# Rounded weights ahead of their remainders on TensorE, and a two-part normalised x in the convolutional feed-forwards

**Profile.** The page is one execution under the profiler, slowest core; times in us unless marked ns, Lnnn a source line. Parts: engine busy times, 40 slices in busy tenths (PEclk is TensorE's granted clock), DMA queues, the critical chain, the costliest instruction groups (busy, mean ns, idle before and its releaser), DMA issues.

```text
span 1404.0 us, 29738 instructions
## 1 busy us (share of the span) xinstructions
PE 1380.6 (98%) x10540; PEld 1317.4 (94%) x10540; DVE 1029.3 (73%) x1657; ACT 954.7 (68%) x1645; POOL 409.0 (29%) x412
## 2 busy tenths in 40 slices
PE   9999999999999999999999999999999999999998
PEld 7899999999999999999999899889999989988998
DVE  6867776988748878888578768665488776866557
ACT  5633347655876576557876868657878787756866
POOL 4343001432303333333145027122033402621203
PEclk9999999999999999999999999999999999999999
DMA  5533215555665654556656235555655614665662
GB/s 208 179 106 94 80 32 179 173 173 178 192 198 157 185 184 150 179 168 192 208 153 189 66 120 167 190 187 173 203 151 160 211 45 151 198 191 186 190 191 93
DMA packets 63160, 225.65 MB, mean 161 GB/s; under 512 B 7008, under 2 KB 8416, under 8 KB 63072
## 3 DMA queue, kind: packets, MB, share of 16 engines
q1 hardware_dynamic: 62064, 221.47, 51.7%
q10 hardware_dynamic: 1008, 3.01, 0.6%
HBM read 223.40 MB, written 1.05 MB: 160 GB/s over the span
## 4 chain that ended last, share of the span: by engine, by line
PE 78%; DVE 12%; ACT 4%; issue 4%; DMA 1%; DVEq 0%; SPq 0%; POOL 0%; ACTq 0%
PE bank L442 17%; PE bank L444 17%; PE bank L443 17%; PE bank L606 7%; DVE w_lo L1862 4%; PE bank L607 4%; PE bank L491 1%; ACT w_hi L1198 1%; PE bank L610 1%; DVE x_lo L1890 1%; PE bank L480 1%; PE bank L954 1%; PE bank L952 1%; PE bank L953 1%; DVE cv L2283 1%
## 5 line engine op out<-in xcount | busy, mean ns | idle before, releaser
L442 PE MATMUL bank<-x_hi,w_hi 128*128 128x262 f32 (+6 forms) x1584 | 456.6, 288 | 5.3 <-DVE w_lo L1862 2.5
L444 PE MATMUL bank<-x_hi,w_lo 128*128 128x262 f32 (+6 forms) x1584 | 448.5, 283 | 0.0
L443 PE MATMUL bank<-x_lo,w_hi 128*128 128x262 f32 (+6 forms) x1584 | 448.4, 283 | 0.0
L1862 DVE TENSOR_TENSOR w_lo<-raw,w_hi 128x1024 fp32r<-128x1024 f32 x294 | 378.0, 1300 | 37.8 <-ACT w_hi L1198 31.0
L1198 ACT ACTIVATE w_hi<-raw 128x1024 fp32r<-128x1024 f32 x298 | 312.0, 1051 | 43.0 <-PE bank L444 26.7
L442 PEld LDWEIGHTS bank<-x_hi,w_hi 128*128 128x128 f32 x1584 | 298.8, 189 | 14.8 <-issue 9.8
L443 PEld LDWEIGHTS bank<-x_lo,w_hi 128*128 128x128 f32 x1584 | 299.1, 189 | 0.3
L444 PEld LDWEIGHTS bank<-x_hi,w_lo 128*128 128x128 f32 x1584 | 298.8, 189 | 0.0
L1860 DVE SCALAR_TENSOR_TENSOR w_lo<-raw,negmean,w_hi 128x1024 fp32r<-128x1024 f32 x120 | 159.5, 1332 | 138.5 <-ACT w_hi L1196 137.9
L444 PE MATMUL bank<-a_hi,w_lo 128*128 (+2 forms) x704 | 198.0, 281 | 0.0
L443 PE MATMUL bank<-a_lo,w_hi 128*128 (+2 forms) x704 | 197.9, 281 | 0.0
(11 more groups left out here) (484 smaller groups left out, 2550.9 us busy)
## 6 DMA issues: line engine op xcount, KB each, us to landing
raw<-w SPq DMA_DIRECT2D x418, 512.0 KB, 3.7
h<-h SPq DMA_DIRECT2D x4, 272.0 KB, 4.6
out<-h SPq DMA_DIRECT2D x8, 128.0 KB, 1.9
T<-cs ACTq DMA_DIRECT2D x1, 960.0 KB, 6.1
con_b<-cb ACTq DMA_DIRECT2D x1, 712.0 KB, 5.6
con_g<-ca ACTq DMA_DIRECT2D x1, 421.5 KB, 6.1
p_raw<-pin ACTq DMA_DIRECT2D x1, 256.0 KB, 2.6
smx<-pin ACTq DMA_DIRECT2D x1, 256.0 KB, 5.9
```

The lines of the kernel that those rows point to most:

```text
L442: pe.matmul(o, wh, xh, start=first, stop=False)
L443: pe.matmul(o, wh, xl, start=False, stop=False)
L444: return pe.matmul(o, wl, xh, start=False, stop=last)
L1862: V.tensor_tensor(w_lo[:, slot, :], raw[:, slot, :], w_hi[:, slot, :].bitcast(F32), ALU.subtract).then_inc(S("lo_ready"), 1)
```

**Old kernel.**

| | before |
|---|---|
| time, median of 3 runs | 1405.13 us (1404.63 to 1405.82) |
| the profiled execution's own time | 1405.81 us |
| its span | 1404.0 us |
| TensorE (PE) busy | 1380.6 us, 98% |
| VectorE (DVE) busy | 1029.3 us, 73% |
| ScalarE (ACT) busy | 954.7 us, 68% |
| GpSimd (POOL) busy | 409.0 us, 29% |
| share of the chain that ended last | PE 78%, DVE 12%, ACT 4%, issue 4% |

**Task.**

```python
def conv_ffn(h, w_up, conv_w, w_down):
    u, gate = jnp.split(h @ w_up, 2, axis=-1)
    u = causal_dwconv(u, conv_w)
    return (jax.nn.silu(u) * gate) @ w_down

def swiglu(x, w1, w3, w2):          # the last two blocks
    return (jax.nn.silu(x @ w1) * (x @ w3)) @ w2

for i in range(DEPTH):              # the first two blocks
    mix = gated_deltanet(...) if i % N_MIXERS == 0 else short_conv_mixer(...)
    h = layer_norm(ALPHA * h + mix, ln_mix_g[i], ln_mix_b[i])
    h = layer_norm(ALPHA * h + conv_ffn(h, ffn_w_up[i], ffn_conv[i], ffn_w_down[i]), ln_ffn_g[i], ln_ffn_b[i])
```

**Patch.** Each unit now starts on TensorE when its rounded weights are ready: the sixteen (in the row stages, as many as the banks allow) `w_hi` matmuls come first, and the wait for the remainder stands ahead of the `w_lo` matmuls. The first pair after a norm takes its `w_lo` matmuls two tiles later. In the convolutional feed-forwards pairs nine to twenty-two use `x2`, without the two extra columns; there ScalarE takes tap 0 and VectorE taps 1 and 2 and the product with the gate directly from the banks, which they release. ScalarE makes eight more `x2` high parts and GpSimd eight more low parts in the first eight pairs of each. In the forgetting attention the second group of value units is cut in two around the first head's turn, and the exponents of the third head are taken one step earlier. `swiglu`'s units and the value units get the same order of weights.

```diff
-            x2 = sb("x2", [P, KT, 2, SEQ], F32R, where=ffn)
+            x2 = sb("x2", [P, KT, 2 * N_MIX], F32R, where=ffn)
...
+        raw_pairs = [KT, KT, RAW_PAIRS, RAW_PAIRS]
+        halves_x = [N_MIX, N_B, SEQ, SEQ]
+        def x2_high(i, k):
+            return x2[:, k, 0:halves_x[i]]
+        def x2_low(i, k):
+            return x2[:, k, halves_x[i]:2 * halves_x[i]]
...
             def start_unit(u, s, wait_acc=True):
-                pe.wait_ge(S("lo_ready"), u + 1)
+                pe.wait_ge(S("hi_ready"), u + 1)
...
+            def rounded(o, wh, xh, xl, first):
+                pe.matmul(o, wh, xh, start=first, stop=False)
+                pe.matmul(o, wh, xl, start=False, stop=False)
             def panels(u0, n, N, x_set=None, x=(x_hi, x_lo), off=0, narrow=0):
                 def columns(s):
...
                 def body(u, s, j, x_before=None):
                     slot = s % RING
                     start_unit(u, s)
+                    cols = columns(s)
+                    o = acc[slot][:, 0:cols.stop - cols.start]
                     for k in range(KT):
                         if x_before is not None:
                             pe.wait_ge(S("x_ready"), x_before + k + 1)
-                        c = slice(k * P, k * P + P)
-                        cols = columns(s)
-                        mm = three(acc[slot][:, 0:cols.stop - cols.start], w_hi[:, slot, c], w_lo[:, slot, c], x[0][:, k, cols],
-                                   x[1][:, k, cols], k == 0, k == KT - 1)
+                        rounded(o, w_hi[:, slot, k * P:k * P + P], x[0][:, k, cols], x[1][:, k, cols], k == 0)
+                    pe.wait_ge(S("lo_ready"), u + 1)
+                    for k in range(KT):
+                        mm = pe.matmul(o, w_lo[:, slot, k * P:k * P + P], x[0][:, k, cols], start=False, stop=(k == KT - 1))
                     mm.then_inc(S("unit_done"), 1)
...
+                def remainders(i):
+                    k = order[i]
+                    for q, u in enumerate((u0, u0 + 1)):
+                        if i == 0:
+                            pe.wait_ge(S("lo_ready"), u + 1)
+                        pe.matmul(acc[u % RING][:, 0:N - narrow * q], w_lo[:, u % RING, k * P:k * P + P], x[0][:, k, narrow * q:N], start=False, stop=False)
                 for i, k in enumerate(order):
...
-                            pe.wait_ge(S("lo_ready"), u + 1)
+                            pe.wait_ge(S("hi_ready"), u + 1)
...
-                        pe.matmul(o, w_lo[:, u % RING, c], x[0][:, k, narrow * q:N], start=False, stop=False)
+                    if i >= 2:
+                        remainders(i - 2)
                     if i == 2 and between is not None:
                         variance(*between)
+                remainders(KT - 2)
+                remainders(KT - 1)
...
+                def row(u, s, k, banks, first):
+                    for m in banks:
+                        o, wh, wl, xh, xl = parts(u, s, k, m)
+                        rounded(o, wh, xh, xl, first)
+                    pe.wait_ge(S("lo_ready"), u + 1)
+                    for m in banks:
+                        o, wh, wl, xh, xl = parts(u, s, k, m)
+                        mm = pe.matmul(o, wl, xh, start=False, stop=False)
+                    return mm
                 def one(u, s, k):
                     ready(u, k)
...
-                narrow = 2 * up_conv[n // 2]
-                after_norm(n, u0, N, narrow)
-                panels(u0 + 2, 34, N + 2, narrow=narrow)
+                split_x = (x2[:, :, 0:N], x2[:, :, N:2 * N])
+                after_norm(n, u0, N, 2)
+                panels(u0 + 2, 2 * KT - 2, N + 2, narrow=2)
+                pe.wait_ge(S("x2_ready"), KT * (n // 2 + 1))
+                panels(u0 + 2 * KT, 36 - 2 * KT, N, None, split_x, narrow=2)
                 mean_of_h(n + 1, N)
-                panels(u0 + 36, 2 * FT - 36, N + 2, narrow=narrow)
+                panels(u0 + 36, 2 * FT - 36, N, None, split_x, narrow=2)
                 pe.wait_ge(S("hm_set"), n + 2)
...
+                before_last()
+                turn(0)
+                score(2)
+                last()
+                turn(1)
+                score(3)
+                times_v(0)
+                for hd in range(2, n + 1):
                     if hd + 2 < n:
                         score(hd + 2)
                     if hd < n:
                         turn(hd)
-                    if hd >= 1:
-                        times_v(hd - 1)
+                    times_v(hd - 1)
...
+                def conv_pair(u, s, j, last=False):
+                    par = (s - u0) // 2 % 2
+                    M = N - 2
+                    act.wait_ge(S("unit_done"), u + 1)
+                    A(cv[:, par, 0:M], acc[s % RING][:, 0:M], ACT.Copy, scale=par_col(conv, j * 3)).then_inc(S("ffn_tap0"), 1)
+                    split(u + RING, s + RING)
+                    row_mean(u + (RING + 1), s + RING + 1)
+                    if last:
+                        act.wait_ge(S("unit_done"), u + 2)
+                        ahead(u + 1, s + 1)
+                    act.wait_ge(S("ffn_taps"), j + (cbase + 1))
+                    act.sem_inc(S("acc_used"), 1)
+                    A(sl[:, par, 0:M], cv[:, par, 0:M], ACT.Silu).then_inc(S("ffn_silu"), 1)
+                    if not last:
+                        act.wait_ge(S("unit_done"), u + 2)
+                        ahead(u + 1, s + 1)
+                    act.wait_ge(S("ffn_product"), j + (base + 1))
+                    act.sem_inc(S("acc_used"), 1)
+                    A(at(a_hi, j, slice(0, M)), av[:, par, 0:M], ACT.Copy).then_inc(S("a_hi"), 1)
...
                     if conv is None:
-                        for k in range(2 * j, 2 * j + 2) if j < KT // 2 else ():
-                            which = (3, 5)[ups[0] - 2]
-                            act.wait_ge(S("ln_h1"), KT * which + k + 1)
-                            A(x2[:, k, 0, :], h[:, k, 0:SEQ], ACT.Identity, bias=par_col(f"ln_b{2 * ups[0]}", k), scale=par_col(f"ln_g{2 * ups[0]}", k)).then_inc(S("x2_hi"), 1)
-                            gain_and_bias(2 * ups[0], which, k, N)
-                    elif isinstance(j, int) and j < KT:
-                        gain_and_bias(2 * ups[0], (0, 2, 3, 5)[ups[0]], j, N)
+                        tiles = range(2 * j, min(2 * j + 2, KT))
+                    else:
+                        tiles = range(2) if j == 0 else range(j + 1, min(j + 2, KT))
+                    for k in tiles:
+                        which = (0, 2, 3, 5)[ups[0]]
+                        act.wait_ge(S("ln_h1"), KT * which + k + 1)
+                        A(x2_high(ups[0], k), h[:, k, 0:N], ACT.Identity, bias=par_col(f"ln_b{2 * ups[0]}", k), scale=par_col(f"ln_g{2 * ups[0]}", k)).then_inc(S("x2_hi"), 1)
+                        gain_and_bias(2 * ups[0], which, k, N)
...
-                    if hd >= 2:
+                    if hd >= 3:
                         exponents(g)
                     if hd >= 1:
                         after(g - 1, hd - 1, ob)
                     if hd == 1:
+                        exponents(g + 1)
...
+                def conv_pair(u, s, j):
+                    par = (s - u0) // 2 % 2
+                    M = N - 2
+                    t, gate, c = acc[s % RING], acc[(s + 1) % RING], cv[:, par, 0:M]
+                    dve.wait_ge(S("ffn_tap0"), j + (cbase + 1))
+                    V.scalar_tensor_tensor(out=c, in0=t[:, 1:N - 1], scalar=par_col(conv, j * 3 + 1), in1=c, op0=ALU.mult, op1=ALU.add).then_inc(S("ffn_tap1"), 1)
+                    ahead(u, s)
+                    dve.wait_ge(S("ffn_tap1"), j + (cbase + 1))
+                    V.scalar_tensor_tensor(out=c, in0=t[:, 2:N], scalar=par_col(conv, j * 3 + 2), in1=c, op0=ALU.mult, op1=ALU.add).then_inc(S("ffn_taps"), 1)
+                    ahead(u + 1, s + 1)
+                    dve.wait_ge(S("unit_done"), u + 2)
+                    dve.wait_ge(S("ffn_silu"), j + (base + 1))
+                    dve.wait_ge(S("a_ready"), j + (base + 1))
+                    V.tensor_tensor(av[:, par, 0:M], gate[:, 0:M], sl[:, par, 0:M], ALU.mult).then_inc(S("ffn_product"), 1)
...
             def low_parts(i, n, N, M):
-                if i >= 2:
-                    for k in range(KT):
-                        G.tensor_tensor(h[:, k, 0:N], r[:, k, 0:N], rstd[:, 0:N], ALU.mult).then_inc(S("ln_h1"), 1)
-                    kept[0] += 1
+                kept[0] += 1
+                def times(k):
+                    G.tensor_tensor(h[:, k, 0:N], r[:, k, 0:N], rstd[:, 0:N], ALU.mult).then_inc(S("ln_h1"), 1)
+                def low_half(k):
+                    pool.wait_ge(S("x2_hi"), KT * i + k + 1)
+                    pool.wait_ge(S("ln_h"), KT * n + k + 1)
+                    G.tensor_tensor(x2_low(i, k), h[:, k, 0:N], x2_high(i, k).bitcast(F32), ALU.subtract).then_inc(S("x2_ready"), 1)
+                for k in range(KT if i >= 2 else KT // 2):
```

(133 more changed lines are left out.)

**After the run.** Run time went up by 0.72%.

The changed kernel took 1415.24 us (median of 4 runs, 1414.30 to 1415.78) against 1405.34 us before: ratio 1.0072, 95% interval 1.0058 to 1.0086, 9.9 us slower.

What follows compares the result with a forecast made beforehand. TensorE was taken to bound the kernel, following VectorE in the second convolutional feed-forward's pairs. Gains 4.7 + 1.2 + 3.5 + 0.5 less 1.5 made 8.4 us, so 1397 us, range 1390 to 1403.

Steps and rivals of the forecast that it cites:

- the making of the normalised x: First eight pairs, convolutional feed-forwards: VectorE-bound, eight more GpSimd subtractions and ScalarE passes stretch remainder passes, taking 1.5 us back.
- The case named for the other side: GpSimd work stretches VectorE 0.7 us in each of sixteen pairs, two-part x late at the ninth: 1409 us; slower 0.06.
- Pairs nine to twenty-two would be bound by TensorE: Both convolutional feed-forwards: without rstd scalings TensorE sets the pace, 4.7 us; two columns fewer give 1.2 us.
- Starting on rounded weights: TensorE's units: remainders get two thirds of a unit of slack, 3 to 4 us back, 3.5 in the sum.
- the reordered attention: Forgetting attention: the reordering was put at a gain of 0.5 us.
- the order of the weights costs time: Experiments' rival two, TensorE's order of weights: the order alone would take 1411 us or more; no chance given.
- VectorE, a pair or more behind at the ninth pair, is the limit by itself: Experiments' rival one, ninth pair: VectorE's backlog of some 11 us limits; without the wait, 1403 us or more; no chance given.

Runs made afterwards that it cites:

- the order of the weights alone: The kernel before with only the new order of weights on TensorE and the forgetting attention's reordering, x2 keeping its layout: 1400.22 us, ratio 0.9962.
- the x2 part alone: The kernel before with x2, the taps from the banks and GpSimd's and ScalarE's new work, TensorE's order as before: 1415.33 us, ratio 1.0071.
- the normalised x early: The whole change, but with x2 made two tiles a pair in the first four pairs of the convolutional feed-forwards: 1402.61 us, ratio 0.9981 against before.

**Why the prediction was wrong.**

The kernel became 9.9 us slower where 8.4 us faster was forecast. The main cause is one wait that the sum left out: in each of the two convolutional feed-forwards TensorE stops for 6.0 us at the ninth of 22 pairs of weight units, because the last low part of the normalised x comes out of GpSimd that late, and then runs about 5 us at half its clock. With the changed pairs reading the unscaled operand and not waiting, everything else in place, the kernel took 1400.76 us, 5.0 us less than before; with the normalised x used two pairs later it took 1400.01 us, 5.4 us less. The stop is worth about 15 us.

- *The step that failed: the making of the normalised x was priced only by what it takes from VectorE (1.5 us), and its lateness was kept as a remote case.* The price was near: in the first eight pairs the whole change took 1.2 and 0.8 us more than the order of the weights alone. What was not worked out is when the last tile is ready and when it is needed. It is made behind the low part (`a_lo`) of the seventh pair's hidden tile, the product with the gate, and needed as soon as TensorE ends the eighth. The trace of the kernel before already had the answer, in GpSimd's timeline:

```profile
282.59 0.75 POOL L2740 TENSOR_TENSOR a_lo<-av,a_hi 128x260 fp32r<-128x260 f32 x1 [3.66 <-ACT a_hi L1497]
283.31 1.79 POOL L2735 TENSOR_TENSOR h<-both,rstd 128x262 f32<-128x262 f32 x1
```

  The low part of the seventh pair's hidden tile ended at 283.34 us, and TensorE went over to the ninth pair at 281.5. Whatever was queued behind it was late by 1.8 us before it took any time itself. In the changed kernel that `a_lo` ended at 286.8 us, with TensorE at the ninth pair at 282.0, and the subtraction took 0.92 us more. Some 0.9 us of this wait is that `a_lo` itself: it took 1.69 us instead of 0.75, because a remainder pass of VectorE (raw weights less rounded ones) had started 0.12 us ahead of it and stretched it, as the last section shows.
- *The case named for the other side was half right and had too little weight.* It had the two-part x late at the ninth pair, and VectorE stretched by 0.7 us in each of sixteen pairs, some 11 us, together 1409 us, with a 6% chance. The lateness came, and the stop alone undid the 5 us that the rest gains and 10 more. The stretch cost far less: TensorE lost 2.0 us in the sixteen pairs against the order of the weights alone.
- *TensorE's lead over VectorE was counted as a gain only.* Units begun on rounded weights make TensorE reach the ninth pair earlier; VectorE, ScalarE and GpSimd get there no sooner, so the lead turns into waiting. With the order of before, the x2 part alone waits 4.1 us each time; with the new order 6.0. Both kernels end the same 9.9 us over the kernel before, although the order alone makes it 5.2 us faster.
- *Pairs nine to twenty-two would be bound by TensorE and give 4.7 + 1.2 us: right in kind, 1.2 us too much.* With the normalised x early, the fourteen pairs, but for their last three matmuls, took 81.8 and 80.7 us instead of 84.1 and 83.1: 2.3 + 2.4 = 4.7 us in all, the shorter operand included.
- *Starting on rounded weights was put at 3.5 us, and the reordered attention at 0.5: together too low.* Both alone gave 5.2 us.
- *The sum.* Without the stop the change is worth 5.0 to 5.4 us, not 8.4, since its parts do not add up. The order alone takes 5.2 us off; with the normalised x from the eleventh pair as well it is 5.4. In the two up-projections the second part gains 2.4 + 2.0 us in the last fourteen pairs and gives 1.2 + 0.7 back in the first eight; the other 2.3 us are lost outside them. Some 1.7 of these lie in the last two feed-forwards, where the trace of the order alone has the 512-column matmuls of each up-projection, from the first to the last, in 88.62 us and every trace with both the order and the new `x2` in 89.47 (89.96 before, and with the new `x2` alone). TensorE's code there differs between the order alone and the others only in how `x2` is laid out; that the layout costs the 0.85 us was not tested, and the remaining 0.6 us was not traced to a stage.
- *The rivals.* That the order of the weights costs time falls with 1400.22 us for it alone. That VectorE, a pair or more behind at the ninth pair, is the limit by itself is worth about 1 us: without any wait for the normalised x the second feed-forward's fourteen pairs took 81.8 us, with that x made early 80.7.

**What to carry to other kernels.**

When a stage is handed a new operand, price its lateness as well as its work: find, in the trace of before, when the queue that will make it finishes the instruction it is to stand behind, and when the reader comes. Every engine in that chain may be a pair or more behind the one that reads, and speeding up the reader lengthens the wait, here from 4.1 to 6.0 us. Where the maker has no slack, use the operand later before making it earlier: two pairs later gave 15.2 us, two tiles a pair gave 12.6.

**What the runs showed of the hardware.**

A stop of TensorE costs more than its length. After 6.0 us without a matmul the granted clock was 0.50 (the 1.2 GHz level of the two) for the next 5 us: 23 matmuls where the full level gives 42, 19 x 0.12 = 2.3 us on top of the wait. After the stop of 4.1 us in the kernel without the new order of weights the clock was 0.50 for 2.9 us.

When VectorE's remainder pass and GpSimd's subtraction meet, the one that starts second is stretched. VectorE in the changed kernel, two such passes:

```profile
260.63 1.22 DVE L1935 TENSOR_TENSOR w_lo<-raw,w_hi 128x1024 fp32r<-128x1024 f32 x1
...
267.31 1.69 DVE L1935 TENSOR_TENSOR w_lo<-raw,w_hi 128x1024 fp32r<-128x1024 f32 x1
```

GpSimd at the same two times:

```profile
260.75 1.70 POOL L2829 TENSOR_TENSOR a_lo<-av,a_hi 128x260 fp32r<-128x260 f32 x1 [3.17 <-ACT a_hi L1569]
...
267.28 0.65 POOL L2829 TENSOR_TENSOR a_lo<-av,a_hi 128x260 fp32r<-128x260 f32 x1 [3.03 <-ACT a_hi L1569]
```

VectorE first, at 260.63: its pass takes 1.22 us and the subtraction 1.70. GpSimd first, at 267.28: the subtraction takes 0.65 us and the pass 1.69. Over that whole trace the 34 passes that GpSimd's work joined after their start took 1.21 to 1.23 us, as the undisturbed ones did, and the 62 that began during such work up to 2.18. The Trainium skill, page "SBUF — State Buffer", section "Who interferes with whom", says that a VectorE instruction with two inputs in SBUF contends with a GpSimd instruction that reads SBUF, and that the order of issue decides which one is held up. These rows agree on both.
